# Prompt scan: a tile's three scalings on VectorE instead of GpSimd, and the bias rows in one store

**Profile.** One profiled execution on the slowest core, in us unless ns is written; L12 is line 12 of the kernel. 1 busy time (PEld: TensorE's weight loads), 2 busy tenths in 40 slices (PEclk: granted clock), 3 DMA queues, 4 the chain that ended last, 5 costly groups with the idle time before them and its releaser, 6 DMA issues.

```text
span 3087.1 us, 57712 instructions
## 1 busy us (share of the span) xinstructions
PE 2969.0 (96%) x22382; PEld 2781.3 (90%) x22382; DVE 1106.0 (36%) x1940; ACT 1013.9 (33%) x1983; POOL 1124.0 (36%) x911
## 2 busy tenths in 40 slices
PE   8999999988887989998999999999999999999998
PEld 7999977776765669988999999999999999999998
DVE  3144320017335763135222222222222233434444
ACT  4122322244235773235222222222222223434433
POOL 2444323343001224445444444444444444444443
PEclk9999999998999999999999999999999999999999
DMA  7333343331537004433222222222222222222234
GB/s 194 82 82 82 85 128 92 90 96 31 114 135 158 2 22 148 138 110 101 82 82 82 82 83 82 82 82 82 82 82 82 83 81 83 81 83 81 81 111 142
DMA packets 385851, 285.39 MB, mean 92 GB/s; under 512 B 95603, under 2 KB 322003, under 8 KB 384396
## 3 DMA queue, kind: packets, MB, share of 16 engines
q1 hardware_dynamic: 383620, 279.04, 31.5%
q10 hardware_dynamic: 2112, 4.72, 0.4%
HBM read 259.98 MB, written 31.97 MB: 95 GB/s over the span
## 4 chain that ended last, share of the span: by engine, by line
PE 87%; ACT 4%; issue 3%; DVE 3%; SPq 2%; POOL 1%; DMA 0%; DVEq 0%; POOLq 0%; ACTq 0%; PEldq 0%
PE ps L2396 17%; PE ps L1794 15%; PE ps L1796 15%; PE ps L1795 15%; PE ps L2294 7%; PE ps L1854 3%; PE ps L1855 3%; PE ps L1856 3%; SPq L576 1%; PE ps L2261 1%; ACT scores_p L984 1%; PE ps L2227 1%; ACT pT_prompt L995 1%; PE ps L2240 1%; PE ps L2152 1%
## 5 line engine op out<-in xcount | busy, mean ns | idle before, releaser
L1736 POOL TENSOR_TENSOR w_lo<-w_raw,w_hi 128x512 fp32r<-128x512 f32 x572 | 740.6, 1295 | 1107.5 <-ACT w_hi L1093 626.6
L1794 PE MATMUL ps<-hT_hi,w_hi 128*128 128x288 f32 x3520 | 1048.0, 298 | 1.0 <-DVE hT_lo L1156 0.6
L1795 PE MATMUL ps<-hT_lo,w_hi 128*128 128x288 f32 x3520 | 1040.7, 296 | 0.0
L1796 PE MATMUL ps<-hT_hi,w_lo 128*128 128x288 f32 x3520 | 1037.2, 295 | 0.0
L1796 PEld LDWEIGHTS ps<-hT_hi,w_lo 128*128 128x128 f32 x3520 | 665.2, 189 | 0.0
L1794 PEld LDWEIGHTS ps<-hT_hi,w_hi 128*128 128x128 f32 x3520 | 661.4, 188 | 3.0 <-DVE hT_lo L1156 0.8
L1795 PEld LDWEIGHTS ps<-hT_lo,w_hi 128*128 128x128 f32 x3520 | 662.8, 188 | 0.0
L1093 ACT ACTIVATE w_hi<-w_raw 128x512 fp32r<-128x512 f32 x328 | 208.3, 635 | 814.0 <-PE ps L1796 814.0
L1668 POOL TENSOR_TENSOR w_lo<-w_raw,w_hi 128x512 fp32r<-128x512 f32 x176 | 233.0, 1324 | 415.1 <-ACT w_hi L772 415.1
L772 ACT ACTIVATE w_hi<-w_raw 128x512 fp32r<-128x512 f32 x258 | 162.9, 631 | 610.6 <-PE ps L1796 229.6
L755 DVE TENSOR_TENSOR act_lo<-ffn_act_T,act_hi 128x576 fp32r<-128x576 f32 x172 | 219.2, 1275 | 319.0 <-ACT act_hi L748 318.8
(11 more groups left out here) (384 smaller groups left out, 3591.7 us busy)
## 6 DMA issues: line engine op xcount, KB each, us to landing
w_raw<-in_ffn_w_gate SPq DMA_DIRECT2D x172, 256.0 KB, 2.8
w_raw<-in_ffn_w_up SPq DMA_DIRECT2D x172, 256.0 KB, 2.8
w_raw<-in_ffn_w_down SPq DMA_DIRECT2D x172, 256.0 KB, 3.0
w_raw<-in_w_in SPq DMA_DIRECT2D x144, 256.0 KB, 2.7
w_raw<-in_w_out SPq DMA_DIRECT2D x64, 256.0 KB, 3.3
w_raw<-in_w_in SPq DMA_DIRECT2D x64, 128.0 KB, 2.7
cmp_rows<-in_cache_kv SPq DMA_DIRECT2D x64, 128.0 KB, 3.1
kv_rows<-in_cache_kv SPq DMA_DIRECT2D x32, 256.0 KB
```

The lines of the kernel that those rows point to most:

```text
L1736: pool.tensor_tensor(w_lo[:, u % 2, :], w_raw[:, u % 4, :], w_hi[:, u % 2, :].bitcast(F32), ALU.subtract).then_inc(lo_done, 1)
L1794: pe.matmul(o, W[0], X[0], start=(k == 0), stop=False)
L1795: pe.matmul(o, W[0], X[1], start=False, stop=False)
L1796: i = pe.matmul(o, W[1], X[0], start=False, stop=(k == KT - 1))
```

**Timings so far.**

| | us |
|---|---|
| median of 3 runs (3082.89 to 3093.74) | 3093.53 |
| the profiled execution's own time | 3088.88 |
| its span in the trace | 3087.1 |
| TensorE busy | 2969.0 (96%) |
| VectorE busy | 1106.0 (36%) |
| ScalarE busy | 1013.9 (33%) |
| GpSimd busy | 1124.0 (36%) |

**Computes.**

```python
def ssd_scan(x, a, bm, cm, h0):          # x = xs * dt
    def step(h, inp):                    # one chunk of 128 tokens
        xc, ac, bc, cc = inp
        acum = jnp.cumsum(ac, axis=1)
        decay = jnp.where(causal, jnp.exp(seg), 0.0)
        y = jnp.einsum('bign,bjgn,bijgr,bjgrp->bigrp', cc, bc, decay, xc)
        y = y + jnp.einsum('bign,bgrpn->bigrp', cc, h) * jnp.exp(acum)[..., None]
        to_end = jnp.exp(acum[:, -1:] - acum)
        h = (h * jnp.exp(acum[:, -1])[..., None, None]
             + jnp.einsum('bjgn,bjgrp->bgrpn', bc, xc * to_end[..., None]))
        return h, y
...
y = y + xs * d_skip                      # then * silu(z), grouped RMSNorm
...
bias = rel_table[rel_bucket(dist)]       # one value per head and distance
```

**Change tried.** The three scalings of each tile are issued by VectorE. Those of tile 0 come before the first unit; those of tile t+1 come one each after the second, third and fourth unit of tile t. `x_to_end` is not made for the sample tile, which does not use it. GpSimd keeps the gating products. The bias table's columns are loaded in four pieces into the scratch's order of heads, so that the bias rows come out in that order and leave in one store with an outer size of 16. The counts that other engines wait for follow.

```diff
-            sp.dma_start(tab[0:32, :], A["rel_table"]).then_inc(ld_c, 16)
+            for o in (0, 4, 8, 12):
+                sp.dma_start(tab[0:32, rb_row(o):rb_row(o) + 7:2], A["rel_table"][:, o:o + 4], allow_slow_non_contiguous=True).then_inc(ld_c, 16)
...
                 if k == 3:
                     sp.wait_ge(rb_ready, 1)
-                    for h in range(0, NH, 4):
-                        sp.dma_start(dram(rb, 16 * rb_row(h) * BL, [[32 * BL, 4], [BL, 16], [1, BL]]),
-                                     brow[h:h + 4, :].unsqueeze(1).broadcast_to([4, 16, BL])).then_inc(rb_stored, 16)
+                    sp.dma_start(rb, brow[:].unsqueeze(1).broadcast_to([NH, 16, BL])).then_inc(rb_stored, 16)
                 if k == 7:
-                    sp.wait_ge(rb_stored, 64)
+                    sp.wait_ge(rb_stored, 16)
...
-            act.wait_ge(pool_ch, 5 + 4)
+            act.wait_ge(pool_ch, 4 + 4)
...
+            def x_dt_scaled(t):
+                n, sl = TILES[t][1], (t + 1) % 2
+                dve.wait_ge(tokT_evac, 3 * (t + 1))
+                if t >= 2:
+                    dve.wait_ge(y_ready, 4 * (t - 1))
+                dve.tensor_tensor(xh(xdt[0:n, sl, :]), xh(xsk[0:n, t, :]), bc(dt_[0:n, t, :], [n, NH, 64]), ALU.mult).then_inc(pool_ch if t < 4 else xt_ready, 1)
+            def x_end_scaled(t):
+                n, sl = TILES[t][1], (t + 1) % 2
+                dve.wait_ge(pool_ch, t + 1)
+                dve.tensor_tensor(xh(xte[0:n, sl, :]), xh(xdt[0:n, sl, :]), bc(ete[0:n, t, :], [n, NH, 64]), ALU.mult).then_inc(xt_ready, 1)
+            def skip_scaled(t):
+                n = TILES[t][1]
+                dve.tensor_tensor(xh(xsk[0:n, t, :]), xh(xsk[0:n, t, :]), bc(dsk[0:n, :], [n, NH, 64]), ALU.mult).then_inc(skip_ready, 1)
+            dve.wait_ge(exps_ready, 1)
+            x_dt_scaled(0)
+            x_end_scaled(0)
+            skip_scaled(0)
             for w in range(21):
                 if w < 20:
                     mask_unit(w)
                     mix_unit(w)
                 if w >= 1:
                     out_unit(w - 1)
+                t = w // 4 + 1
+                if t < 5:
+                    if w % 4 == 1:
+                        x_dt_scaled(t)
+                    if w % 4 == 2 and t < 4:
+                        x_end_scaled(t)
+                    if w % 4 == 3:
+                        skip_scaled(t)
...
-            dve.wait_ge(ld_c, 16 * 8)
+            dve.wait_ge(ld_c, 16 * 11)
...
-            def x_scaled(t):
...
-            def skip_scaled(t):
...
-            pool.wait_ge(exps_ready, 1)
-            x_scaled(0)
-            skip_scaled(0)
             for t, (t0, n) in enumerate(TILES):
-                if t < 4:
-                    x_scaled(t + 1)
-                    skip_scaled(t + 1)
                 for g in range(4):
...
-            pe.wait_ge(ld_c, 16 * 8)
+            pe.wait_ge(ld_c, 16 * 11)
```

More of the change, by code:

```diff
@@ L219, in build @@
         seq4 = small[0:64, 200:204]
-        pool_ch = sem("pool_chain")
+        pool_ch = sem("x_dt_then_zeroed_columns")
         decw = at("decay_weights", [128, 2, 4, 128], RA + 31744)
@@ L1297, in out_unit @@
                 dve.tensor_tensor(y, y, tmp2[0:n, :] if t < 4 else yoff[:, 256 * g:256 * g + 256], ALU.add).then_inc(unit_done, 1)
+            xh = lambda ap: ap.rearrange("c (h p) -> c h p", h=NH)
+            def x_dt_scaled(t):
[15 more added lines that the diff above has]
+            skip_scaled(0)
             for w in range(21):
@@ L1672, in _ @@
             join(pool, 1)
-            def x_scaled(t):
[L1676 to L1683, removed]
-            def skip_scaled(t):
-                n = TILES[t][1]
-                xh = xsk[0:n, t, :].rearrange("c (h p) -> c h p", h=NH)
-                pool.tensor_tensor(xh, xh, bc(dsk[0:n, :], [n, NH, 64]), ALU.mult).then_inc(skip_ready, 1)
-            pool.wait_ge(exps_ready, 1)
-            x_scaled(0)
-            skip_scaled(0)
             for t, (t0, n) in enumerate(TILES):
-                if t < 4:
-                    x_scaled(t + 1)
-                    skip_scaled(t + 1)
                 for g in range(4):
```

**Forecast.** TensorE is busy 96% of the span, so gains lie in two stretches where it is not: scan -11.6 + 10.7, about -1 us; compression -11.8 - 1.5 + 2, about -11. Sum -12 us: 3081 us, between 3070 and 3092.

**Effect.** The edit saved 0.57% of the run time.

| | before | after |
|---|---|---|
| median us (7 runs each) | 3086.66 (3082.89 to 3093.74) | 3071.61 (3067.99 to 3077.6) |
| span of the profiled execution | 3087.1 | 3066.7 |

The ratio is 0.9943, with a 95% interval of 0.9933 to 0.9954: faster by 0.57%, or 17.6 us of 3086.66 (14.2 to 20.7). The two medians of the table alone give 0.9951, or 15.1 us, and the interval reaches down to a gain of 0.46%. The median before is lower than the 3093.53 of the first three runs, because four more are in it.

The account below looks back on a forecast made before the run.

Parts of the forecast that it names:

- the likeliest case: Whole kernel: time within 0.5% of before, chance 0.62; 0.5% of the span is 15.5 us.
- the scan's term: Scan of 20 units, 675 to 748 us: -11.6 + 10.7, net about -1 us.
- The store: Compression: one store of outer size 16 drains some four times faster, removing nearly all of TensorE's 11.8 us wait.
- The lower clock behind the wait: Compression: 1 to 2 us of lower clock after TensorE's idle time goes with the wait; counted as -1.5 us.
- The extra table loads: Head of the compression: three more small loads, 0.5 to 1.1 us each, cost about 2 us.
- VectorE's new operations: Scan: 14 operations of 128x1024 at about 1.15 us; eleven remain after the scan starts, 12.7 us.
- the case for a slower kernel: Store still bound by few engines, cache loads delayed 3 us, VectorE's operations 1.6 us each: about 3101 us; slower 0.03.
- the 2 us put on VectorE's idle time: Scan: about 2 us of the eleven operations' 12.7 us fall into waits that tile 0 has today.
- 11.6 us of stretching: Scan, tiles 1 to 3: time GpSimd's scalings take from VectorE while they run, about 11.6 us, goes.

**Why the prediction was wrong.**

The prediction was 3081 us, with no change beyond 0.5% as the likeliest case. Measured were 3071.6 us, inside its range of 3070 to 3092 but 0.57% faster (0.9943, 0.9933 to 0.9954), so the likeliest case did not come. The measured gain has two separate causes: the single bias store shortens the compression by 10.5 us, and the scan, with GpSimd's scalings on VectorE, is 8.3 us shorter. The prediction had 11 us for the first and 1 us for the second; the scan's term is the step that failed.

- **The store: right in size, and in mechanism as far as the runs tell.** It was to spread over more DMA engines, since its outer size is 16 and not 4, so that the loads behind it come in time. The queue was held 0.66 us instead of 7.51, the DMA engines were 95% busy during the drain instead of 25%, and TensorE's waits for the cache rows fell from 11.8 to 1.7 us. The lower clock behind the wait, put at 1 to 2 us, went as well: before, the granted clock was 0.50 from 805 to 810 us and 0.78 from 810 to 815, after, it was 1.00 from 755 to 860. Cut into four stores that each keep the outer size of 16, the transfer stayed fast (78% busy in the 22 us behind it, 1.4 us of waits, a compression of 110.9 us), so the number of stores was not what cost. The Trainium skill, "DMA: Bandwidth & Descriptors", section "Rules for kernel authors", says that an outermost dimension smaller than 16 confines a transfer to at most that many engines; the trace agrees, by the 25% beside the 95%. Not told apart by any run is the number of SBUF partitions that a store reads from, which is four in each store of four heads and 16 in the others.
- **The extra table loads: right.** About 2 us at the head were forecast; the first transposed rows reached VectorE 21.1 us behind the start of the copy of the convolution rows instead of 19.4, 1.7 us later, of which 1.2 us are a new wait of TensorE.
- **VectorE's new operations: right.** A scaling of 128x1024 was put at 1.15 us; they take 1.22 us, 1.14 from one start to the next. The eleven in the scan cost 12.5 us against the 12.7 forecast. They did not become 1.6 us beside GpSimd's gating products, as the case for a slower kernel had it: GpSimd's product is the one that got longer, from 0.72 to 1.64 us, off the path.
- **The failed step: the 2 us put on VectorE's idle time.** The sum took 11.6 us of stretching off, added 12.7 us of new operations and let 2 us of these fall into time in which VectorE waits. From one start to the next, the instructions that VectorE had before take 13.1 us less (the mixings of scores 5.9, the state's scalings 4.5, the last sums of a unit 2.7), 1.5 us more than counted, and the idle time in the scan fell by 7.5 us, from 9.6 to 2.2. So -13.1 + 12.5 - 7.5 = -8.1, and the scan went from 72.8 to 64.6 us.
- **What the idle time was.** In these executions most of it was TensorE's clock. Before, a stretched mixing of VectorE left TensorE waiting for 3.25 us (1.9 us busy from 725 to 730 us), the granted clock behind that was 0.52 (0.50 is its lower level), and VectorE then waited for slow matmuls, once for 2.20 us. With nothing moved and only TensorE's gaps filled with matmuls that nobody reads, the kernel before kept its clock until 735 us, VectorE's idle time was 4.4 us, and the scan took 67.7 us instead of 72.8. The rest, some 2 us, is what the prediction had: up to 690 us VectorE was idle for 5.5 us before, 3.8 with the gaps filled, and 1.1 with the new scalings in their place. The 5.1 us are the clock's price in one execution; the unchanged scan took 72.8, 72.7 and 69.9 us in three traced ones, and against the last it would be 2.2.
- **Not handed back.** With the scalings moved alone the kernel took 0.9975 (0.9965 to 0.9986) of the time before, a gain of 7.7 us (4.3 to 10.8); with the single store alone, and TensorE kept busy while it waits for the first rows, 0.9965 (0.9950 to 0.9979). Their product is 0.9940. With the single store alone as the change has it, it is 0.9978, and the product 0.9953.

What stays open: with the single store alone and nothing to fill the gap, TensorE waited 1.67 us for the first rows, ran at 0.50 of its clock from 780 to 805 us, and the compression took 122.3 us in the execution that was traced. The whole change has such a gap of 1.2 us and kept its clock in its own trace. Why one fell and the other did not was not settled.

**What to carry to other kernels.**

When an instruction of the pacing engine is stretched, price also what the engines that it feeds do meanwhile: here the stretch itself was nearly an even trade (13.1 us for 12.5), and the scan's gain came from VectorE waiting less, in the traced executions mostly because TensorE no longer stood idle and then worked at its lower clock. Look for it in windows of 5 to 10 us of the granted clock: the profile's page, in slices of 77 us, shows 8 tenths for the slice of the scan and 9 for all others. And before a transfer goes into a queue that loads wait behind, look at its outer size: four heads in a store or all sixteen was worth 10 us.

**What the runs showed of the hardware.**

- A VectorE instruction with both inputs in SBUF and a GpSimd instruction with SBUF inputs hold each other up: the state's scaling took 1.78 us instead of 0.41 beside a GpSimd scaling, which itself took up to 2.35 us instead of 1.90, while the sums that read PSUM beside it stayed at 0.41. The Trainium skill, "SBUF — State Buffer", section "Who interferes with whom", has the rule that an instruction of VectorE contends with GpSimd's reads when it has two inputs in SBUF, and not when it has at most one and is outside the modes that use two ports; the trace agrees, by the 1.78 and the 0.41.
- A store during which the DMA engines were 25% busy holds up its queue: the last two of the four stores took 2.92 and 3.63 us to issue, and the first cache load behind them 3.90 us, where a load otherwise takes 0.60.
- After an idle gap the granted clock stood at its lower level from 780 to 805 us in one execution, with TensorE busy for 24.6 of the 25 us, doing 119 matmuls; another, with the gap filled, did 201 in the same stretch at the higher level.
